# A bank of its own for the transposed k of a retention block

### What is the reference?

```python
h_x = _modulate(_rms_norm(x, norm1_gain[l]), sh1, sc1)
h_c = _modulate(_rms_norm(ctx, norm1_gain[l]), csh1, csc1)
...
u, q, k, v, g, ga, gb = jnp.split(h_x @ w_in, list(IN_SPLITS), axis=-1)
...
q = _apply_rope(_to_heads(q), cos, sin)
k = _apply_rope(_to_heads(k), cos, sin) * scale
v = _to_heads(v)
kc = _to_heads(h_c @ w_in[:, K_OFF:K_OFF + RET_WIDTH]) * scale
...
scores = jnp.einsum('bhnid,bhnjd->bhnij', qc, kc) * intra_decay[None, :, None]
o_intra = jnp.einsum('bhnij,bhnjv->bhniv', scores, vc)
...
y = jax.nn.sigmoid(gate_a) * y_four + jax.nn.sigmoid(gate_b) * y_ret
x = x + g1 * (y @ w_out)
h2 = _modulate(_rms_norm(x, norm2_gain[l]), sh2, sc2)
x = x + g2 * _sq_relu_mlp(h2, w_mlp1[l], w_mlp2[l])
```

### What does the change do?

The transpositions of k leave the common order `SIDE`. They write bank 6 and have two counts of their own: `kt_done` counts transposed tiles, `kt_free` the copies that ScalarE made of them. Those of x, and all later users of `SIDE`, keep banks 2 and 3 in turn. The eight entries of k taken out are an even number, so that the later ones keep their banks.

```diff
@@ -62,11 +62,9 @@
 for _s in range(10):
     if _s < 5:
         SIDE += [("x", _s + 1, 0), ("x", _s + 1, 1)]
-    if _s >= 3:
-        SIDE += [("kt", _s - 3)]
     if _s >= 4 and _s + 2 < 10:
         SIDE += [("x", _s + 2, 0), ("x", _s + 2, 1)]
-SIDE += [("kt", 7)] + [("kv", t) for t in range(7, 0, -1)] + [("kv", 0)]
+SIDE += [("kv", t) for t in range(7, 0, -1)] + [("kv", 0)]
@@ -408,6 +406,8 @@
         side_free = [sem("side_free0"), sem("side_free1")]
+        kt_done = sem("kt_done")
+        kt_free = sem("kt_free")
@@ -1202,8 +1202,9 @@
                 if s >= 5:
                     t = s - 5
-                    copy_side(("kt", t), kT[:, :, t * P:(t + 1) * P],
-                              ps[:, side_bank(("kt", t)), :].rearrange("p (a j) -> p a j", a=PAIRS))
+                    act.wait_ge(kt_done, t + 1)
+                    A(kT[:, :, t * P:(t + 1) * P], ps[:, 6, :].rearrange("p (a j) -> p a j", a=PAIRS), ACT.Copy
+                      ).then_inc(kt_free, 1)
@@ -2835,7 +2836,11 @@
             def k_transposes(t):
 
                 pe.wait_ge(main_free[MIDX[("k", t)] % 2], MIDX[("k", t)] // 2 + 1)
-                transposes(("kt", t), [kv[:, t, q * P:(q + 1) * P] for q in range(4)])
+                if t:
+                    pe.wait_ge(kt_free, t)
+                for q in range(4):
+                    tr = nc.tensor.transpose(ps[:, 6, q * P:(q + 1) * P], kv[:, t, q * P:(q + 1) * P], ident[:])
+                tr.then_inc(kt_done, 1)
@@ -2895,7 +2900,7 @@
                 if n:
                     pe.wait_ge(combined, n)
-                side_out(pe, ("kt", n))
+                pe.wait_ge(kt_free, n + 1)
                 side_out(pe, ("qt", n))
```

### Where does the old version spend its time?

The page is one execution under the profiler, slowest core; times in us unless marked ns, Lnnn a source line. Parts: engine busy times, 40 slices in busy tenths (PEclk is TensorE's granted clock), DMA queues, the critical chain, the costliest instruction groups (busy, mean ns, idle before and its releaser), DMA issues.

```text
span 1310.8 us, 16742 instructions
## 1 busy us (share of the span) xinstructions
PE 1279.7 (98%) x6140; PEld 1043.2 (80%) x6140; DVE 876.5 (67%) x1397; ACT 604.9 (46%) x1039; POOL 147.1 (11%) x87
## 2 busy tenths in 40 slices
PE   4999999999999999999999999999999999999997
PEld 1778788888888878878778888888888888888886
DVE  3563577752556987768579766556646568868966
ACT  6862221242123543352668655545545443554544
POOL 0216330102230000014530000000000000000000
PEclk9999999999999999999999999999999999999999
DMA  9414220202156455567942544444438986568634
GB/s 381 153 33 145 81 97 1 65 13 66 65 193 221 140 193 202 178 243 273 306 178 84 166 171 158 148 145 161 140 125 280 314 278 227 161 212 263 193 102 162
DMA packets 95098, 220.09 MB, mean 168 GB/s; under 512 B 12436, under 2 KB 12692, under 8 KB 93992
## 3 DMA queue, kind: packets, MB, share of 16 engines
q1 hardware_dynamic: 83184, 189.58, 42.8%
q10 hardware_dynamic: 10040, 23.15, 5.0%
q0 software_dynamic: 1792, 6.29, 1.4%
HBM read 167.59 MB, written 51.40 MB: 167 GB/s over the span
## 4 chain that ended last, share of the span: by engine, by line
PE 86%; DMA 6%; DVE 4%; ACT 2%; POOL 1%; issue 1%; SPq 1%; ACTq 0%; DVEq 0%
PE ps L2719 15%; PE ps L2721 14%; PE ps L2720 14%; PE ps L3255 8%; PE ps L3263 8%; PE ps L3258 7%; PE ps L3093 3%; PE ps L3098 3%; PE ps L3095 3%; PE ps L3281 3%; DMA raw<-in_w_stream 2%; DMA ada_in<-in_w_ada 2%; PE ps L2797 1%; POOL ring_lo L1005 1%; PE ps L2919 1%
## 5 line engine op out<-in xcount | busy, mean ns | idle before, releaser
L1005 POOL TENSOR_TENSOR ring_lo<-raw,ring_hi 128x1024 fp32r<-128x1024 f32 x42 | 102.7, 2455 | 505.2 <-ACT ring_hi L1088 505.1
L2719 PE MATMUL ps<-t_hi,s_hi 128*128 128x512 f32 x392 | 153.1, 391 | 0.0
L2721 PE MATMUL ps<-t_hi,s_lo 128*128 128x512 f32 x392 | 153.1, 391 | 0.0
L2720 PE MATMUL ps<-t_lo,s_hi 128*128 128x512 f32 x392 | 153.1, 390 | 0.0
L1641 ACT ACTIVATE s_hi<-s_raw 128x512 fp32r<-128x512 f32 x112 | 70.5, 629 | 114.3 <-DMA b<-in_w_stream 59.8
L2598 DVE TENSOR_TENSOR s_lo<-s_raw,s_hi 128x512 fp32r<-128x512 f32 x112 | 77.3, 690 | 43.5 <-ACT s_hi L1641 42.9
L2719 PE MATMUL ps<-ring_hi,hT_hi 128*128 128x512 f32 x232 | 94.1, 406 | 0.0
L2721 PE MATMUL ps<-ring_hi,hT_lo 128*128 128x512 f32 x232 | 90.6, 391 | 0.0
L2720 PE MATMUL ps<-ring_lo,hT_hi 128*128 128x512 f32 x232 | 90.6, 390 | 0.0
L2719 PEld LDWEIGHTS ps<-t_hi,s_hi 128*128 128x128 f32 x392 | 73.6, 188 | 16.2 <-DVE t_lo L2602 0.4
L2720 PEld LDWEIGHTS ps<-t_lo,s_hi 128*128 128x128 f32 x392 | 73.6, 188 | 15.9
(11 more groups left out here) (474 smaller groups left out, 3153.5 us busy)
## 6 DMA issues: line engine op xcount, KB each, us to landing
s_raw<-ff_scr SPq DMA_DIRECT2D x112, 256.0 KB, 2.8
raw<-in_w_stream SPq DMA_DIRECT2D x34, 512.0 KB, 4.3
ff_scr<-ffs SPq DMA_DIRECT2D x16, 1024.0 KB, 4.8
t_raw<-in_w_stream SPq DMA_DIRECT2D x64, 256.0 KB, 3.3
w_B_raw<-in_w_stream SPq DMA_DIRECT2D x48, 256.0 KB, 2.7
ff_scr<-ffa SPq DMA_DIRECT2D x16, 768.0 KB, 4.5
b<-in_w_stream SPq DMA_DIRECT2D x48, 256.0 KB, 4.2
ada_in<-in_w_ada SPq DMA_DIRECT2D x8, 1024.0 KB, 15.1
```

The costliest lines, as they stand in the source:

```text
L1005: nc.gpsimd.tensor_tensor(lo_ap, raw_of(i), hi_ap.bitcast(F32), ALU.subtract).then_inc(split, 1)
L2719: M(dst, lhsT=l_hi, rhs=r_hi, start=first, stop=False, skip_group_check=goes_on)
L2720: M(dst, lhsT=l_hi, rhs=r_lo, start=False, stop=False, skip_group_check=goes_on)
L2721: return M(dst, lhsT=l_lo, rhs=r_hi, start=False, stop=last, skip_group_check=goes_on)
```

### What were the times without the change?

| what | before |
|---|---|
| median of 3 runs | 1314.22 us (1313.39 to 1314.47) |
| the profiled execution's own time | 1312.61 us |
| its span | 1310.8 us |
| PE (TensorE matmul) busy | 1279.7 us, 98% |
| DVE (VectorE) busy | 876.5 us, 67% |
| ACT (ScalarE) busy | 604.9 us, 46% |
| POOL (GpSimd) busy | 147.1 us, 11% |
| PE share of the chain that ended last | 86% |

### What happened to the run time?

The edit hardly moved the run time (-0.21%).

| what | before | after |
|---|---|---|
| median of 13 runs each | 1313.39 us | 1310.53 us (1309.11 to 1312.39) |
| ratio to before | | 0.9979, 95% interval 0.9971 to 0.9987 |
| the profiled execution's own time | 1312.61 us | 1310.53 us |
| its span | 1310.8 us | 1308.7 us |
| PE's share of the chain that ended last | 86% | 90% |

The kernel is faster by 2.8 us, or by 1.7 to 3.8 us with the interval. The median of the 13 runs of before, the first three among them, is 0.8 us under the median of those three alone (1314.22 us).

The account below looks back on a forecast made before the run. TensorE was taken to bound the kernel between 60 and 90 us, busy 29.0 of 30 us. Removing four waits at 0.5 us each, 2.0 us in all, took 1314.22 to 1312.2 us, range 1310.8 to 1314.0.

Parts of the forecast that it names:

- Where the gain comes from: Between 60 and 90 us, TensorE's four waits for ScalarE's k copy in a shared bank go; recorded wait 1.0 us.
- The size in the steps: Twelve transpositions in each of four steps fall from 1.70 to about 1.1 to 1.2 us: 0.5 us each, 2.0 us.
- That all of it lies on the path: All 2.0 us from the four steps shortens the kernel, since TensorE has hardly a gap afterwards.
- VectorE and ScalarE would keep up: At 60 to 90 us both have a fifth of the time free, so shorter steps should not make them the limit.
- The step that failed: Whole kernel: 2.0 us, or 0.15%, saved in the four steps, giving 1312.2 us.
- The likeliest case: Whole kernel: a real gain smaller than the bound of 0.2%, 1312.2 us; chance of within 0.2%, 0.75.
- That the later waits follow TensorE's own progress: After the four steps, TensorE's remaining waits follow its own progress, so the whole 2.0 us stays on the path.
- The rival with a slower end, later transfers that collide: Feed-forward part: shifted weight transfers double TensorE's few waits, about 1318 us; chance of slower by over 0.2%, 0.04.

Follow-up runs that it names:

- the second comparison: The changed kernel, unedited, timed once more against the kernel before: 1310.86 us, ratio 0.9985 (0.9975 to 0.9996).

### Why was the prediction wrong?

The kernel was forecast to go from 1314.22 to 1312.2 us, with a range of 1310.8 to 1314.0; it measured 1310.53 us against 1313.39 us before, ratio 0.9979 (0.9971 to 0.9987).

**Where the gain comes from: right.** The main cause of the measured gain is that TensorE no longer waits, four times in the first stage, for ScalarE to copy the rotated k out of a bank that the next x half wants. The trace shows the stretch of these four steps at 29.02 us before and 27.22 us after, in a second trace of the same kernel 27.23 us. With this wait alone put back, and k still in its own bank, the stretch took 29.02 us and the kernel 1312.95 us, ratio to before 1.0005 (0.9994 to 1.0017), and 2.1 us more than the changed kernel timed beside it. So no gain of the bank as such was seen, and one of 0.8 us or more lies outside the interval. The Trainium skill, Perfetto Trace Analysis, in the section Optimizing Tensor Performance, says that independent matmul groups should rotate through different PSUM banks so that their evacuation overlaps the next group. The trace agrees: the copy's 0.60 us now lie under 1.04 us of x transpositions.

**The size in the steps: slightly high.** The forecast put the gain at 0.5 us in each step, 2.0 us in all: the twelve transpositions of a step were to fall from 1.70 us to 1.1 to 1.2. They took 1.23 us, and a whole step went from 7.24 or 7.26 us to 6.80 or 6.81: 0.45 us, 1.80 in all. Reading the idle time alone, 1.0 us for four waits, would have given little more than half. The rows show where most of the rest is: four transpositions are recorded as 0.60 us long, but without a wait the next work starts 0.44 us after them (66.81 to 67.25 us), and a wait's row counts from the recorded end only. These 0.16 us and the 0.25 us make 0.41 of the 0.45.

**That all of it lies on the path: right, as far as the intervals tell.** When TensorE was given 20 needless blocks in each of the four steps, the stretch grew to 35.88 us, 6.86 more than before, and the kernel by 8.4 us (6.7 to 10.1). When both x halves had to wait for the copy, the stretch grew by 1.83 us and the kernel by 0.4 us (-0.9 to +1.8). One for one is at the edge of both intervals, from opposite sides. Four needless blocks in the place of the wait made the stretch 28.90 us and took the gain away too (1313.45 us, ratio 1.0009). The forecast that VectorE and ScalarE would keep up held: after the change TensorE is busy for all of the 30 us from 60 to 90 us.

**The step that failed: from the 2.0 us of the steps to the time of the whole kernel.** The forecast took the 2.0 us from 1314.22 us, the median of three executions, put every change outside the four steps at nothing, and let the result fall only 1.4 us below its middle. Both terms missed in the same direction. Thirteen executions of the kernel before gave 1313.39 us, 0.8 us less than the three. The measured drop was 2.9 us instead of 2.0: 1.8 us in the steps, and 1.0 to 1.1 us outside them. Together that makes the 1.7 us between 1312.2 and 1310.53 us. As a ratio the sum was sound: 1.80 of 1313.39 us is 0.9986, inside the measured interval, and the second comparison gave 0.9985 (0.9975 to 0.9996). But the range left little room for what medians of one program differ by: the kernel before came out at 1312.45 us (17 executions), 1313.03 (35), 1313.39 (13) and 1313.70 us (12). The likeliest case, a gain under 0.2%, was missed by as little: the first comparison says 0.21%, the second 0.15%.

**That the later waits follow TensorE's own progress: only in part.** Beyond the 1.80 us the first pair of traces differed by 1.5 us in three later waits of TensorE and by 1.35 us, the other way, ahead of the first k transposition. With the 1.80 us this makes 1.95 of the 2.1 us between the two spans; the rest of the 2.9 us between the medians stands in no trace. In the second trace of the kernel after, the four later waits summed to 3.5 us, as before the change (3.6 us), where the first had 2.2. One of them hangs on a transfer: VectorE's first work on the residual ran once x had landed, at 658.74 us in the trace before and 656.77 in the first one after, and TensorE waited for it for 0.65 to 2.70 us over the seven traces. The transfer of x is issued behind eleven weight transfers, each of which waits for GpSimd to split an earlier block. The rows of the eleven before the change, after it, and with the wait put back:

```profile
601.51 45.31 SPq L854 DMA_DIRECT2D raw<-in_w_stream  x11
```

```profile
599.27 45.59 SPq L854 DMA_DIRECT2D raw<-in_w_stream  x11
```

```profile
602.00 47.57 SPq L854 DMA_DIRECT2D raw<-in_w_stream  x11
```

In six of the seven traces the eleven began 54.57 to 54.58 us ahead of the same transposition on TensorE; they took 45.59 us where TensorE then waited 0.65 us, 46.59 for 1.31, and 47.03 to 47.68 us for 2.44 to 2.70. In the trace before they began 1.1 us later and took 45.31 us, for a wait of 1.49 us. So the wait roughly follows how long these transfers took, and that isn't tied to the length of the steps: before, with the long steps, they took least. The start varied too: the first k transposition began at 59.28 to 61.32 us, in kernels that are alike up to there. So the 1.0 us that the first comparison has over the 1.80 us is taken as scatter. That is not shown strictly: the wait for x was 0.65 and 1.31 us in the two traces with the short steps and 1.49 to 2.70 us in the five with longer ones, and no run tells whether this is chance. Against a real link speaks that it didn't grow with the delay: 2.44 us with the stretch 6.86 us longer than before, 2.70 us with it no longer. The two traces with the wait put back, moreover, are of executions of 1316.74 and 1316.29 us, 3 to 4 us above the medians of their kernels, and so may show more waiting than was typical.

**The rival with a slower end, later transfers that collide: did not happen.** From the end of the wait for x, at about 660 us, to the last matmul the two traces took 641.8 and 641.7 us.

### What carries over to other kernels?

On a saturated TensorE, look for the short gap that repeats at each step, and ask which buffer's reader it waits for; where a bank is free, give the slow reader its own: here that cost nothing that could be measured. Price such a gap by the start-to-start time of the step with and without it, not by the idle column: here 0.45 us against 0.25. When the effect is a thousandth or two of the time, forecast it as a ratio, and let the range hold what two identical programs differ by: here the medians of one kernel lay up to 1.3 us apart.

### What did the runs show of the hardware?

In two runs a wait on data was followed by a lower clock. With the wait of the k copy back, before the second or before both halves of x, TensorE stood idle for 2.70 and 2.55 us, up to about 664 us; then its granted clock was 0.72 on average from 665 to 670 us, between its levels of 1.2 and 2.4 GHz. The stretch and the timeline of TensorE in the kernel with the wait before the second half:

```profile
665.00:670.00 5.00, 5.00 (x23) 4.17 (x22) 3.68 (x6) 2.90 (x6) 2.55 (x2) 0.72 0.43 143
```

```profile
663.97 1.59 PE L2798 MATMUL ps<-ident,xa 128*128 128x128 f32 x8 [2.70 <-DVE a_raw L2372]
665.21 0.78 PE L2720 MATMUL ps<-ring_hi,yT_hi 128*128 128x512 f32 x1
665.79 0.63 PE L2721 MATMUL ps<-ring_lo,yT_hi 128*128 128x512 f32 x1
...
669.20 0.39 PE L2722 MATMUL ps<-ring_hi,yT_lo 128*128 128x512 f32 x1
```

A matmul took 0.63 us instead of 0.39 until the clock was back. From this row to the last matmul the kernel took 1307.05 - 663.97 = 643.08 us, against 641.8 without the dip, so it cost about 1.3 us; with the wait before both halves it was 1306.59 - 663.48 = 643.11 us. Waits of 2.44 and 2.47 us at the same place, in the kernels with needless blocks, were not followed by a dip there, so these runs don't show what decides it. Such dips are one part of the scatter; two executions also show one during the first 30 us, where TensorE waits for the conditioning weights (0.59 from 20 to 25 us in the second trace of the kernel after).

The granted clock on record doesn't show every slowdown of TensorE. In the execution of the kernel before that took 5564 us it stands at 1.00, yet TensorE was busy for 5546.5 us, and the mean of a 128x512 matmul was 1.1 us where the usual trace has 0.39. First that execution, then the usual one; the last numbers are busy us, mean ns of one and idle us before:

```profile
L2720 PE MATMUL ps<-t_lo,s_hi 128*128 128x512 f32 x392 | 430.9, 1099 | 0.0
```

```profile
L2720 PE MATMUL ps<-t_lo,s_hi 128*128 128x512 f32 x392 | 153.1, 390 | 0.0
```

No run shows why.
